# Norm and rotation of keys and queries done between the projection's products

**Profiler page.** One profiled execution on the slowest core, in us unless ns is written; L12 is line 12 of the kernel. 1 busy time (PEld: TensorE's weight loads), 2 busy tenths in 40 slices (PEclk: granted clock), 3 DMA queues, 4 the chain that ended last, 5 costly groups with the idle time before them and its releaser, 6 DMA issues. The chain is left out here.

```text
span 1026.4 us, 16841 instructions; the slowest of 8 cores (1016.2 to 1026.4 us)
## 1 busy us (share of the span) xinstructions
PE 893.5 (87%) x6686; PEld 807.5 (79%) x6686; DVE 632.4 (62%) x1377; ACT 399.1 (39%) x735; POOL 117.2 (11%) x94
## 2 busy tenths in 40 slices
PE   5899999875667778768999999988999799999995
PEld 4799999874334345468888888887999799999995
DVE  5833666771564555756677787641868586666444
ACT  4413454432134524013333332322654464444441
POOL 4311313321100100000000000000000010000001
PEclk9999999995688988889999999995999999999998
DMA  6513433327100000111111110210555546566651
GB/s 153 146 51 94 144 134 109 114 77 190 49 15 29 13 15 23 35 37 30 29 30 29 29 29 19 84 64 0 185 173 178 164 132 190 176 190 174 202 172 42
DMA packets 60109, 96.21 MB, mean 94 GB/s; under 512 B 26816, under 2 KB 37632, under 8 KB 59904
## 3 DMA queue, kind: packets, MB, share of 16 engines
q1 hardware_dynamic: 59872, 94.62, 31.5%
q0 software_dynamic: 160, 0.52, 0.2%
HBM read 82.15 MB, written 12.98 MB: 93 GB/s over the span
## 5 line engine op out<-in xcount | busy, mean ns | idle before, releaser
L87 PE MATMUL fi_b<-fi_h_hi,fi_whi 128*128 128x256 f32 x480 | 139.3, 290 | 9.1 <-DVE fi_h_lo L1969 9.1
L87 PE MATMUL pr_u_ps<-pr_h_hi,pr_whi 128*128 128x258 f32 x456 | 132.6, 291 | 8.9 <-DVE pr_wlo L693 7.3
L87 PE MATMUL fi_b<-fi_h_hi,fi_wlo 128*128 128x256 f32 x480 | 137.6, 287 | 0.0
L87 PE MATMUL fi_b<-fi_h_lo,fi_whi 128*128 128x256 f32 x480 | 137.5, 286 | 0.0
L87 PE MATMUL pr_u_ps<-pr_h_lo,pr_whi 128*128 128x258 f32 x456 | 129.4, 284 | 0.0
L87 PE MATMUL pr_u_ps<-pr_h_hi,pr_wlo 128*128 128x258 f32 x456 | 129.2, 283 | 0.0
L1959 DVE TENSOR_TENSOR fi_wlo<-spare,fi_whi 128x1024 fp32r<-128x1024 f32 (+1 forms) x100 | 119.2, 1197 | 12.9 <-ACT fi_whi L1863 9.8
L1863 ACT ACTIVATE fi_whi<-spare 128x1024 fp32r<-128x1024 f32 (+1 forms) x100 | 103.2, 1034 | 28.6 <-PE fi_b L87 22.9
L87 PEld LDWEIGHTS fi_b<-fi_h_hi,fi_whi 128*128 128x128 f32 x480 | 93.8, 195 | 10.4 <-issue 5.8
L87 PEld LDWEIGHTS pr_u_ps<-pr_h_hi,pr_whi 128*128 128x128 f32 x456 | 86.7, 190 | 11.6 <-DVE pr_wlo L693 8.1
L87 PEld LDWEIGHTS fi_b<-fi_h_hi,fi_wlo 128*128 128x128 f32 x480 | 94.1, 196 | 0.0
(11 more groups left out here) (326 smaller groups left out, 2012.4 us busy)
## 6 DMA issues: line engine op xcount, KB each, us to landing
spare<-w_rest SPq DMA_DIRECT2D x92, 512.0 KB, 4.0
pr_w<-w_in SPq DMA_DIRECT2D x21, 512.0 KB, 5.1
uT<-branches SPq DMA_DIRECT2D x9, 512.0 KB, 2.9
pp_work<-xT SPq DMA_DIRECT2D x16, 258.0 KB, 4.3
blocks_a<-rf_abk SPq DMA_DIRECT2D x12, 256.0 KB, 2.5
spare<-w_rest SPq DMA_DIRECT2D x8, 384.0 KB, 3.6
blocks_a<-rw_abk SPq DMA_DIRECT2D x8, 256.0 KB, 2.5
pp_up<-up_pre SPq DMA_DIRECT2D x4, 384.0 KB, 5.5
```

What stands on the lines that cost most here:

```text
L87: mm = pe.matmul(out, w[a](k), x[b](k), start=start and k == 0 and part == 0, stop=stop and k == kt - 1 and part == 2)
```

**Timings so far.**

| | before |
|---|---|
| time, median of 3 runs | 1029.48 us (1027.79 to 1030.2) |
| profiled execution, its own time | 1028.14 us |
| its span on the slowest core (core 7) | 1026.4 us |
| PE busy | 893.5 us (87%) |
| DVE busy | 632.4 us (62%) |
| ACT busy | 399.1 us (39%) |
| POOL busy | 117.2 us (11%) |
| granted clock, median of either die | 0.924, 0.924 |

**Computes.**

```python
def rms_norm(x, g, eps=1e-6):
    return x * lax.rsqrt(jnp.mean(x * x, axis=-1, keepdims=True) + eps) * g
def apply_rope(x, cos, sin):              # pairs of neighbouring elements of a head of 64
    x1, x2 = x[..., 0::2], x[..., 1::2]
    return interleave(x1 * cos - x2 * sin, x1 * sin + x2 * cos)
def axial_gqa_attention(q, k, v, q_gain, k_gain):      # 8 query heads, 2 key heads, head size 64
    q, k = apply_rope(rms_norm(q, q_gain)), apply_rope(rms_norm(k, k_gain))
    s = jnp.einsum('bqhgd,bkhd->bhgqk', q, k) * 64 ** -0.5
    return jnp.einsum('bhgqk,bkhd->bqhgd', jax.nn.softmax(s), v)
def encoder_layer(x, ...):
    u = rms_norm(x, ln_mix_pre) @ w_in                 # q, k, v, r, rk, rv, wd, ad, gd and the gates
    attn = axial_gqa_attention(...)
    rw = rwkv7_bidirectional(centred_shift_mix(...), ...)   # recurrence in both directions
    x = x + rms_norm((gates * branches(attn, rw)).sum() @ w_out, ln_mix_post)
    return x + rms_norm(ffn(rms_norm(x, ln_ffn_pre)), ln_ffn_post)
```

**Change tried.** Norm and rotation become steps of a class `Rope`, which stand at fixed products of the projection: fifteen places for the keys, from the product after the keys' block on, and fifteen for the queries. Their work tiles lie in parts of the region `spare` that the first preparation fills only later, and two waits guard them there. Instead of two matmuls that join the cosine and the sine part while they take a head out, one matmul swaps the sine part and VectorE adds the cosine part. The results are stored in `uT`, and the attention fetches them by heads, 64 partitions each. The order of the blocks is another one, the products have five PSUM banks instead of six, and the attention's first eight steps are gone, so that the pieces of the second preparation are spread over the steps that remain.

```diff
-BLOCKS = ["wd", "ad", "rk0", "rv0", "q0", "rk1", "q1", "rv1", "q2", "rk2", "q3", "rv2", "k", "rk3", "rv3", "r0", "gd", "v",
-          "r1", "r2", "r3"]
+BLOCKS = ["wd", "ad", "rk0", "rv0", "q0", "k", "q1", "rk1", "q2", "rv1", "q3", "rk2", "r0", "rv2", "r1", "rk3", "r2", "rv3",
+          "gd", "v", "r3"]
...
+class Rope:
+    def __init__(self, a, sem, const, scaled, at, uT, k_att, bank):
+        self.const, self.at, self.uT, self.bank = const, at, uT, bank
+        room = scaled.spare[:, 2 * 3 * PRE:4 * 3 * PRE]
+        pair3 = 3 * PRE
+        self.q_s, self.o, self.cos, self.sin = (room[:, i:i + N] for i in (0, N, pair3, pair3 + N))
+        self.swap = room[:, pair3 + 2 * N:pair3 + 2 * N + P]
+        self.x, self.kept = (k_att, self.q_s), (B_K, B_Q[0])
+        self.rms, self.gains, self.eps = a.sb("rms", [P, CB * NB * 2]), a.sb("gains", [P, GROUPS]), a.sb("eps", [P, 1])
...
+    PARTS = 2
+    def half(self, g):
+        return slice(g * N // self.PARTS, (g + 1) * N // self.PARTS)
+    def sync_step(self, sp, what, u, *_):
+        if what == "load":
+            if u == 0:
+                for tile, src in ((self.gains[:, :], self.at["gains"]), (self.swap, self.at["swap"])):
+                    sp.dma_start(tile, src).then_inc(self.consts_in, 16)
+            else:
+                sp.wait_ge(self.stored, 16 * u)
+            for tile, src in ((self.cos, self.at["cos"]), (self.sin, self.at["sin"])):
+                sp.dma_start(tile, src[u]).then_inc(self.tables_in, 16)
+        if what == "store":
+            sp.wait_ge(self.added, self.PARTS * (u + 1))
+            sp.dma_start(self.uT[self.kept[u]], self.cos).then_inc(self.stored, 16)
+    def pool_step(self, pool, what, u, *_):
+        if what == "rotate":
+            pool.wait_ge(self.tables_in, 32 * (u + 1))
+            pool.wait_ge(self.normed, self.PARTS * (u + 1))
+            pool.tensor_tensor(self.cos, self.cos, self.x[u], ALU.mult).then_inc(self.with_cos, 1)
+    def act_step(self, act, what, u, *_):
+        if what == "square":
+            if u:
+                act.wait_ge(self.turned, self.PARTS * u)
+            act.activation(self.o, self.x[u], ACT.Square).then_inc(self.squares, 1)
+        if what == "root":
+            act.wait_ge(self.sums, u + 1)
+            act.wait_ge(self.eps_set, 1)
+            if u:
+                act.wait_ge(self.spread, u)
+            act.activation(self.rms[:, :], self.bank[:, 0:CB * NB * 2], ACT.Sqrt, scale=1.0 / HD, bias=self.eps[:, :])\
+                .then_inc(self.roots, 1)
+    def dve_step(self, dve, what, u, *g):
+        if what == "spread":
+            dve.wait_ge(self.roots, u + 1)
+            dve.reciprocal(self.rms[:, :], self.rms[:, :]).then_inc(self.inverted, 1)
+            dve.wait_ge(self.inverted, u + 1)
+            dve.tensor_copy(self.o.rearrange("p (t c) -> p t c", c=HD),
+                            self.rms[:, :].unsqueeze(2).broadcast_to([P, N // HD, HD])).then_inc(self.spread, 1)
+        if what == "scale":
+            t = self.half(g[0])
+            dve.wait_ge(self.consts_in, 32)
+            dve.wait_ge(self.turned, self.PARTS * u + g[0] + 1)
+            dve.scalar_tensor_tensor(out=self.x[u][:, t], in0=self.x[u][:, t], scalar=self.gains[:, u:u + 1], in1=self.bank[:, :],
+                                     op0=ALU.mult, op1=ALU.mult).then_inc(self.normed, 1)
+        if what == "rotate":
+            dve.wait_ge(self.tables_in, 32 * (u + 1))
+            dve.wait_ge(self.normed, self.PARTS * (u + 1))
+            dve.tensor_tensor(self.sin, self.sin, self.x[u], ALU.mult).then_inc(self.with_sin, 1)
+        if what == "add":
+            t = self.half(g[0])
+            dve.wait_ge(self.with_cos, u + 1)
+            dve.wait_ge(self.swapped, self.PARTS * u + g[0] + 1)
+            dve.tensor_tensor(self.cos[:, t], self.cos[:, t], self.bank[:, :], ALU.add).then_inc(self.added, 1)
+    def pe_step(self, pe, what, u, *g):
+        if what == "sum":
+            pe.wait_ge(self.squares, u + 1)
+            if u:
+                pe.wait_ge(self.added, self.PARTS * u)
+            for t in range(N // P):
+                mm = pe.matmul(self.bank[:, 2 * t:2 * t + 2], self.o[:, t * P:(t + 1) * P], self.const.hs[:, 0:P:HD],
+                               start=True, stop=True)
+            mm.then_inc(self.sums, 1)
+        if what == "turn":
+            t = self.half(g[0])
+            pe.wait_ge(self.spread, u + 1)
+            if g[0]:
+                pe.wait_ge(self.normed, self.PARTS * u + g[0])
+            for i in range(0, N // self.PARTS, P):
+                mm = pe.transpose(self.bank[:, i:i + P], self.o[:, t.start + i:t.start + i + P], self.const.id[:, :])
+            mm.then_inc(self.turned, 1)
+        if what == "swap":
+            pe.wait_ge(self.consts_in, 32)
+            pe.wait_ge(self.with_sin, u + 1)
+            if g[0]:
+                pe.wait_ge(self.added, self.PARTS * u + g[0])
+            pe.matmul(self.bank[:, :], self.swap, self.sin[:, self.half(g[0])], start=True, stop=True).then_inc(self.swapped, 1)
...
-        BANKS = 6
+        BANKS = 5
...
+        K_DONE, Q_DONE = products_to(B_K) + 1, products_to(max(B_Q)) + 1
+        ROPE = {products_to(B_RV[0]): [("load", 0)]}
+        for u, n0 in enumerate((K_DONE, Q_DONE)):
+            for after, step in enumerate((("square",), ("sum",), ("root",), ("spread",), ("turn", 0), ("scale", 0), ("turn", 1), ("scale", 1),
+                                          ("rotate",), (), ("swap", 0), ("add", 0), ("swap", 1), ("add", 1), ("store",))):
+                if step:
+                    ROPE.setdefault(n0 + after, []).append((step[0], u, *step[1:]))
+            if u == 0:
+                ROPE[n0 + after].append(("load", 1))
...
+                def piece(u, i):
+                    if u == 2 and i == 10:
+                        dve.wait_ge(rope.with_cos, 2)
+                        dve.wait_ge(rope.with_sin, 2)
+                    if u == 3 and i == 10:
+                        dve.wait_ge(rope.stored, 32)
+                    pre.dve(dve, u, i)
...
-        ATTEND = [(what, u) for what in ("norm", "turn", "rotate", "heads") for u in U2]
+        ATTEND = [("parts", 0)]
...
-                sp.dma_start(qk_s[1], uT[B_Q[0]]).then_inc(q_in, 16)
-                for tile, src in ((g_s, at["gains"]), (swap_s, at["swap"])):
-                    sp.dma_start(tile[:, :], src).then_inc(turn_in, 16)
+                queries = uT[B_Q[0]].rearrange("(h c) (i n) -> c i h n", c=HD, n=TB)
                 for u in U2:
-                    for tile, src in ((cos_s, at["cos"]), (sin_s, at["sin"])):
-                        sp.dma_start(tile[u], src[u]).then_inc(tables_in[u], 16)
+                    sp.dma_start(kx[u][0:HD, :], uT[B_K][u * HD:(u + 1) * HD, :]).then_inc(heads_in[u], 16)
+                    for i in range(GH // 2):
+                        sp.dma_start(qx[u][0:HD, i * 2 * TB:(i + 1) * 2 * TB].rearrange("c (h n) -> c h n", h=2),
+                                     queries[:, u * GH // 2 + i, :, :]).then_inc(heads_in[u], 16)
                     if u == 0:
+                        for tile, rows in ((qu_s, "q_rows"), (ku_s, "k_rows")):
+                            sp.dma_start(tile[HD:P, :], at[rows]).then_inc(rows_in, 16)
                         own.sync_start(sp)
                         sp.dma_start(gd_s[:, :], uT[B_GD][:, PRE:N]).then_inc(lora_in, 16)
-                for tile, rows in ((qu_s, "q_rows"), (ku_s, "k_rows")):
-                    sp.dma_start(tile[HD:P, :], at[rows]).then_inc(rows_in, 16)
...
-                    if what == "norm":
+                    if what == "parts":
+
                         if u:
-                            act.wait_ge(q_in, 16)
-                        act.activation(o_s[u], qk_s[u], ACT.Square).then_inc(squares, 1)
-                        act.wait_ge(sums, u + 1)
-                        act.activation(rms_s[u][:, :, :].rearrange("p t h -> p (t h)"), first[:, u * TG:u * TG + NT * 2],
-                                       ACT.Sqrt, scale=1.0 / HD, bias=eps_s[:, :]).then_inc(roots, 1)
-                        if u:
+                            act.wait_ge(shifted, u * NI)
+                        act.wait_ge(heads_in[u], 48)
+                        for tile, hi in ((kx[u], k_hi), (qx[u], q_hi)):
+                            act.activation(hi[0:HD, :], tile[0:HD, :], ACT.Copy).then_inc(hi_ready, 1)
+                        if u == 0:
                             act.wait_ge(lora_in, 16)
                             act.activation(gd_s[:, :], gd_s[:, :], ACT.Sigmoid).then_inc(lora_ready, 1)
-                    if what == "heads":
-
-                        for m, (tile, hi, ps) in enumerate(((ku_s, k_hi, second), (qu_s, q_hi, third))):
-                            act.wait_ge(headed, u * 2 + m + 1)
-                            act.activation((tile if u else hi)[0:HD, :], ps[0:HD, :], ACT.Copy).then_inc(kept if u else hi_ready, 1)
```

(106 more changed lines are left out.)

**Predicted.** The projection was taken as bound by TensorE, the attention's head by a chain of dependent steps over all engines. The sum -38 + 7 + 7 + 1 = -23 us led from 1029.5 to 1006 us, range 994 to 1018.

**Outcome.** Faster: a run takes 0.72% less time than it did.

The changed kernel takes 1023.78 us (median of 7 runs, 1020.46 to 1050.44) against 1030.20 of the kernel before on the same chips; the ratio is 0.9928 (0.9907 to 0.9950), so it is 7.4 us faster (1030.2 times 0.0072), with an interval of 5 to 10 us. Executions in which one die ran slower are left out of every ratio here; the five that count took 1020.46 to 1023.82 us. The profiled execution has a span of 1020.5 us on core 5, its slowest.

What follows compares the result with a forecast made beforehand.

Steps and rivals of the forecast that it cites:

- What the head of the attention gives back: Head of the attention, about 50.6 us before: an estimated 13 us stays, so 37 to 38 us go.
- What the second preparation costs when its first pieces leave the head: Attention: about 9 of 56 preparation pieces move from the old head among the score products, where maxima occupy VectorE: 7 us.
- 1 for the clock: Attention: the clock may come back later relative to the scores, 1 to 2 us, entered in the sum as 1.
- The matmuls' price: Projection: sums, transposes and swap products on TensorE between its products cost about 10 us at the full clock.
- The new order ... may take away a wait: Projection: single-block products set apart may remove a wait like the 3.26 us for a low part near the end.
- net 7 us: Projection: about 10 us of added TensorE work, less the wait the new order may remove, costs 7 us.
- VectorE gets about 10 us more, which its 30% of idle time takes: Projection: VectorE's added work of about 10 us fits its idle time, with no term of its own in the sum.
- The other side that was named: Projection: in-order waits stall products some 1.5 us at each of 30 steps, 45 us, ending at 1037 us; slower had chance 0.05.

Runs made afterwards that it cites:

- the stored tables: Changed kernel with norm and rotation left out, its loaded tables stored in place of keys and queries: 1013.37 us, ratio 0.9845 (0.9809 to 0.9882).

**Why the prediction was wrong.**

The direction was right and the size was not: 23 us of gain were forecast, to 1006 us, and 7.4 were measured, 1023.8 us, outside the range of 994 to 1018. **The main cause is the projection: its products took 24.0 us longer (233.4 against 209.4, median of the cores), where 7 had been forecast, and that took back two thirds of the 36.6 us won at the head of the attention.** Ten of the 24 us come from norm and rotation's steps on the other engines and TensorE's waits for them, which the sum had at zero. That is shown by two kernels: with norm and rotation's matmuls but without their other steps and waits the products took 223.2 us, with all the steps and waits but the matmuls shrunk 231.3.

- **What the head of the attention gives back.** Forecast 37 to 38 us. From the last product to the first score it was 58.9 us and is 22.3, so 36.6 went, 2.5 of them with the new order of blocks alone. This step held. The head that was put at 13 us is 15.1 long, and most of it is waiting for transfers: after the first fetch at 260.45 us ScalarE waited until 268.46 for the keys and queries, and VectorE until 272.92 for the constant rows.
- **What the second preparation costs when its first pieces leave the head.** Forecast 7 us and 1 for the clock. The scores and sums took 1.5 + 4.4 = 5.9 us longer. The size held; how much of it is the preparation and how much the clock was not tried.
- **The matmuls' price, "about 3.6 + 2 + 4.3 = 10 us on the busy engine".** Their busy time is 11.2 us. As an addition to the stage they are worth 6.8 us, when they alone were put back into a kernel without norm and rotation (216.4 to 223.2 us); TensorE's waits there fell from 13.3 to 11.8 us at the same time, so a part of them filled gaps. The term was 3 us too large.
- **"The new order ... may take away a wait", and so "net 7 us".** This step failed in its sign. The order alone made the products 4.1 us longer and the kernel slower, 1033.0 us, ratio 1.0051. A wait of 3.1 us for the low part of a weight near the end went, but one of 3.2 came at another product, and one of 4.2 us came in front of the fourth unit of the preparation; it is in every kernel with this order but the one whose queries' steps stand three products later. In all, the order added 1.2 us of waits and 3.4 us of missing clock to the products. The bank given up cost nothing that can be measured (0.3 us of the stage).
- **"VectorE gets about 10 us more, which its 30% of idle time takes".** This is the step that failed most. An average of idle time says nothing about who stands in front in an engine's order. The steps wait for each other across engines, and each engine works through its list in order. The second half of the queries' transposes waited 4.8 us for VectorE's scaling of the first half (L559). The first half had been transposed by 168.2 us, but VectorE still had the last pieces of a preparation unit ahead of the scaling in its order and came to it at 179.06. The timeline of the changed kernel on core 5:

```profile
167.50 0.66 PE L586 MATMUL pr_rope<-co_id,spare 128*128 128x128 f32 x4 [0.36 <-DVE spare L553]
...
174.09 2.53 DVE L423 SCALAR_TENSOR_TENSOR spare<-pp_work 128x768 f32<-128x768 f32 x1
...
176.55 0.94 DVE L428 TENSOR_TENSOR spare<-pp_work 128x768 f32<-128x768 f32 x1
177.42 0.95 DVE L429 TENSOR_TENSOR spare<-pp_work 128x768 f32<-128x768 f32 x1
...
179.06 0.74 DVE L559 SCALAR_TENSOR_TENSOR spare<-spare,ro_gains,pr_rope 128x512 f32<-128x512 f32 x1
...
179.95 1.09 PE L586 MATMUL pr_rope<-co_id,spare 128*128 128x128 f32 x4 [4.76 <-DVE spare L559]
```

  TensorE was idle until 179.95 us, and then ran at the lower level, 1.2 GHz, in the stretch from 180 to 182.5 us. Over the stage its waits rose from 9.6 to 19.6 us and the time's worth of missing clock from 1.7 to 6.8; 7.8 us of the waits and 1.7 us of the clock came only with these steps (against the kernel that has the matmuls without them), the rest mostly with the order and the stored tables. VectorE itself was busy for 61% of the stage both before and after (123.4 of 202.6 us on the slowest core before, 138.3 of 227.0 on the slowest after), so its share of idle time shows nothing of this.
- **The other side that was named**, in-order waits that stretch the projection by 45 us to 1037, names the right mechanism at a quarter of its size: 10.2 us came with the steps and their waits, of 17.0 for norm and rotation with the matmuls and 24 in all. It had put 1.5 us at each of 30 steps; on the slowest core TensorE waited three times in front of these steps, 4.8, 0.9 and 0.4 us. The bank less that it also named cost nothing. Weights that come late because their queue waits for the stored keys were not tried by themselves, but TensorE's waits for the low part of a weight were 5.0 to 6.4 us on the eight cores, no more than the 5.7 to 6.9 before. The mechanism had been kept out of the sum, and its 1037 us out of the range.

The parts add up as 4.1 (order) + 0.3 (bank) + 2.6 (tables loaded and stored, and the rest of the restructuring; TensorE's waits grew by as much) + 6.8 (matmuls) + 10.2 (the other engines' steps and the waits) = 24.0. The split between the last two depends on the order in which they are added: taken away from the whole kernel, the matmuls were worth 2.1 us in the median and up to 5.5 on the cores whose clock was unchanged. The 2.6 us go with a longer wait for the low part of one weight (on one core 5.2 us instead of 3.2), behind a fetch of the preparation that landed later; what delayed it was not tried. It also stays open why some cores needed 94 to 96 us for the scores in several of the kernels with the short head, where the changed kernel needed 83.7 to 90.0. Their granted clock was lower, and that hid part of what the shorter projections gave: with the queries' steps three products later the median core was some 5 us faster than in the changed kernel and the kernel's time the same within the intervals.

After the gap of 4.76 us TensorE's granted clock was 0.50 from 180 to 182.5 us and 0.85, between its two levels of 0.50 and 1.00, in the next 2.5 us. The Trainium skill, "TensorE: Matmul & The Clock Gate", Part 1, says that the engine falls back to 1.2 GHz when it has idled and needs sustained work to return to 2.4 GHz; the trace agrees, 1.00 as the gap began, 0.50 behind it and 1.00 again in the stretch from 185 us.

**What to carry to other kernels.**

Work moved from a latency-bound head into gaps between a busy engine's products is paid at three prices: its own time on the busy engine, the waits of its chain in every engine's in-order list, and the clock after each gap (here 6.8, 7.8 and 1.7 us of the 17.0 that norm and rotation cost). Before the sum is made, lay the steps beside the list of the other engines at the product where they stand; here a step behind the last pieces of another task on VectorE stalled TensorE for 4.8 us at an average load of 61%. Price a new order of blocks by itself, by what it places at the start of every recurring unit, and give the mechanism that could eat the gain a term in the sum and not only a sentence.

**What the runs showed of the hardware.**

A VectorE operation that started just after a GpSimd operation, both with two operands in SBUF, took nearly three times as long; the GpSimd operation was not slowed. The table product L564 of 128x1024 took 3.35 us beside GpSimd's L533, and the same operation took 1.22 us for the queries, when it came after GpSimd's was done; GpSimd's took 2.38 and 2.36 us. It was so on all eight cores (3.34 to 3.35 against 1.21 to 1.22 us). Timeline of the changed kernel, core 5:

```profile
136.08 2.38 POOL L533 TENSOR_TENSOR spare<-spare,ring 128x1024 f32<-128x1024 f32 x1 [4.10 <-DVE ring L559]
136.19 3.35 DVE L564 TENSOR_TENSOR spare<-spare,ring 128x1024 f32<-128x1024 f32 x1
139.46 1.21 DVE L813 TENSOR_TENSOR pr_wlo<-pr_w,pr_whi 128x1024 fp32r<-128x1024 f32 x1
...
192.79 2.36 POOL L533 TENSOR_TENSOR spare<-spare 128x1024 f32<-128x1024 f32 x1
...
196.16 1.22 DVE L564 TENSOR_TENSOR spare<-spare 128x1024 f32<-128x1024 f32 x1
```

VectorE's 3.35 us are about GpSimd's 2.38 less the 0.11 that it began earlier, plus 1.2 for the work itself (2.27 + 1.2 = 3.5). So splitting the rotation over the two engines saved nothing for the keys: an estimate from these rows is 2 x 1.22 = 2.4 us for both products on VectorE alone, where the pair took 3.5. The low part of the next weight, L813, came at 139.46 us and the product behind it waited 2.35 us for it. A kernel with both products on VectorE was not tried. The Trainium skill, "SBUF — State Buffer", section "SBUF: two separate sides", says that GpSimd and a VectorE operation with two SBUF inputs share a pair of ports by an exclusive lock, and that the one that starts first holds it for the whole instruction; the times above agree with it.

The records of neighbouring matmuls overlap, so their durations must not be added: the sixteen 128x2 matmuls of one sum have a mean of 248 ns each and take 1.92 us together.
